# A new tail, spread row work, shorter routing, and a reordered SBUF layout in a fused three-layer fp32 kernel

### What is the reference?

```python
def hierarchical_moe(h, w_group, b_group, w_expert, b_expert, w_gate, w_up, w_down):
    group_probs = softmax(t @ w_group + b_group)            # 4 groups
    g_p, g_idx = top_k(group_probs, 1)
    in_group = (t @ w_expert + b_expert) of the group g_idx  # 8 experts each
    e_p, e_idx = top_k(softmax(in_group), 2)
    weights = g_p * e_p / sum(e_p)
    for e in range(32):
        hid = silu(t @ w_gate[e]) * (t @ w_up[e])            # 1024 -> 512
        y = y + combine[:, e:e + 1] * (hid @ w_down[e])      # 512 -> 1024
    return y

x = x + hierarchical_moe(rms_norm(x, norm_ffn_g), ...)
return rms_norm(x, final_norm_g)
```

### Which lines change?

It has four parts. (1) Layout in SBUF: the ring and xT keep their places; behind them now come skT, lnrow, smallw and the arena, and only then the constants con, colp and rowS. The allocator starts at byte 16481 of a partition, so the ring begins at 16512, a multiple of 128; before, con (9256 bytes) and colp (1012 bytes) stood ahead of smallw and the arena, and these began at no multiple of 128. (2) Routing: the other groups' logits are lowered by 1e30 and the top eight are taken of all 32, in place of picking out the group's eight; the expert tables are worked out ahead of the sorted columns' low parts. (3) The row numbers and weights are worked out in seven pieces, in blocks 3 to 10, and the turned places are taken in block 12. (4) Tail: the rows of the last two blocks come from one-hot products, and the gathers wait for 33 stored blocks in place of 34; the last block's hidden values are turned between the two halves of the down product before it, into buffers of their own, and the second half of the tokens is summed in PSUM, its x added by an identity product.

```diff
@@ -146,20 +146,20 @@
     xT_at = -(-nc.sbuf_base // 32) * 32
     xT = nc.alloc_sbuf_tensor("xT", [P, KD, T], F32)
     xT_r = nc.alloc_sbuf_tensor_at("xT_rounded", [P, KD * T], F32R, offset=xT_at)
-    con = nc.alloc_sbuf_tensor("con", [P, NCONST], F32)
-    colp = nc.alloc_sbuf_tensor("colp", [P, NCOLS + 8 * len(NORM_COLS)], F32)
+    skT = nc.alloc_sbuf_tensor("skT", [P, 8, NKEYS], F32)
+    lnrow = nc.alloc_sbuf_tensor("lnrow", [P, 2, D], F32)
     smallw_at = -(-nc.sbuf_base // 32) * 32
     smallw = nc.alloc_sbuf_tensor("smallw", [P, NSMALL], F32)
     smallw_r = nc.alloc_sbuf_tensor_at("smallw_rounded", [P, NSMALL], F32R, offset=smallw_at)
-    skT = nc.alloc_sbuf_tensor("skT", [P, 8, NKEYS], F32)
-    lnrow = nc.alloc_sbuf_tensor("lnrow", [P, 2, D], F32)
-    rowS = nc.alloc_sbuf_tensor("rowS", [P, 1188], F32)
     arena_at = -(-nc.sbuf_base // 32) * 32
     arena = nc.alloc_sbuf_tensor("arena", [P, 23784], F32)
     rounded = nc.alloc_sbuf_tensor_at("rounded", [P, 23784], F32R, offset=arena_at)
+    con = nc.alloc_sbuf_tensor("con", [P, NCONST], F32)
+    colp = nc.alloc_sbuf_tensor("colp", [P, NCOLS + 8 * len(NORM_COLS)], F32)
+    rowS = nc.alloc_sbuf_tensor("rowS", [P, 1188], F32)
     ps = nc.alloc_psum_tensor("ps", [P, 8, 512], F32)
...
-    fo = A(8704, TT, D)
-    y_rows = [A(1024 * n, D) for n in range(4)]
-    LAST_ROW = float((BLOCKS - 1) * P)
-    in_last, of_last = [skT[:, tt, :] for tt in range(TT)], [skT[:, 2 + tt, :] for tt in range(TT)]
-    iota_last, hit_last, kept = skT[:, 4, :], skT[:, 5, :], skT[:, 6, 0:4]
-    kept_w = skT[:, 6, 4:8].rearrange("p (a n) -> p a n", a=TT)
+    y_rows = [A(12288 + 1024 * n, D) for n in range(4)]
+    fo = A(16384, TT, D)
+    m_last = A(18432, D)
+    h_hi_last, h_lo_last = xT_r[:, 0:512], xT_r[:, 1024:1536]
+    LAST_ROW = float((BLOCKS - 2) * P)
+    in_last = [skT[:, 2 * tt:2 * tt + 2, :].rearrange("p a n -> p (a n)") for tt in range(TT)]
+    of_last = [[skT[:, 4 + 2 * tt + n, :] for n in range(2)] for tt in range(TT)]
+    iota_last, hit_last, kept = rowS[:, 0:2 * P], rowS[:, 2 * P:4 * P], rowS[:, 4 * P:4 * P + 4]
+    kept_w = rowS[:, 4 * P + 4:4 * P + 8].rearrange("p (a n) -> p a n", a=TT)
+    ROWS_BANKS = ((0, 2), (4, 5))
...
-        def down(b):
+        def down(b, units=range(4)):
+            last_block = b == BLOCKS - 1
+            hh, hl = (h_hi_last, h_lo_last) if last_block else (h_hi, h_lo)
+            banks = (1, 3) if last_block else (6, 7)
             pe.wait_ge(S("mo_h_lo"), b + 1)
-            if b > 0:
+            if b > 0 and not last_block:
                 pe.wait_ge(S("mo_out"), b)
-            for i in range(4):
+            for i in units:
                 m = UNIT_NO["down", b, i]
                 pe.wait_ge(S("mo_lo"), m + 1)
                 q = slice(i * P, (i + 1) * P)
                 for h in range(2):
                     c = slice(512 * h, 512 * h + 512)
-                    last = three_passes(pe, bank(6 + h), (h_hi[:, q], h_lo[:, q]),
+                    last = three_passes(pe, bank(banks[h]), (hh[:, q], hl[:, q]),
                                         (w_hi[m % NUNIT][:, c], w_lo[m % NUNIT][:, c]), i == 0, i == 3)
                 last.then_inc(S("mo_used"), 1)
...
         def rows_of_last():
 
 
-            pe.wait_ge(S("mo_out"), BLOCKS)
             pe.wait_ge(S("last_places"), 1)
+            pe.wait_ge(S("mo_out"), BLOCKS - 1)
             for tt in range(TT):
                 for h in range(2):
-                    last = pe.matmul(bank(2 * tt + h), of_last[tt], m_out[:, 512 * h:512 * h + 512], start=True, stop=True)
+                    pe.matmul(bank(ROWS_BANKS[tt][h]), of_last[tt][0], m_out[:, 512 * h:512 * h + 512], start=True, stop=False)
+                for h in range(2):
+                    if tt == 0:
+                        pe.wait_ge(S(("mo_out", "last_places")[h]), (BLOCKS, 2)[h])
+                    last = pe.matmul(bank(ROWS_BANKS[tt][h]), of_last[tt][1], m_last[:, 512 * h:512 * h + 512],
+                                     start=False, stop=(tt == 0))
+                if tt == 1:
+                    pe.wait_ge(S("rows_known"), 2)
+                    for h in range(2):
+                        last = pe.matmul(bank(ROWS_BANKS[tt][h]), ident, xtok[:, tt, 512 * h:512 * h + 512],
+                                         start=False, stop=True)
                 last.then_inc(S("last_rows"), 1)
 
         for b in range(BLOCKS):
             if b > 0:
                 pe.wait_ge(S("mo_x_hi"), b)
                 pe.wait_ge(S("mo_x_lo"), b)
-            if b == 4:
+            if b == 12:
                 turn_last_places()
             hidden(b, 0)
             hidden(b, 1)
@@ -3071,9 +3087,11 @@
                 turn_hidden(b - 1)
             hidden(b, 2)
             hidden(b, 3)
-            if b > 0:
+            if 0 < b < BLOCKS - 1:
                 down(b - 1)
+        down(BLOCKS - 2, range(2))
         turn_hidden(BLOCKS - 1)
+        down(BLOCKS - 2, range(2, 4))
         down(BLOCKS - 1)
         rows_of_last()
...
             split_hi(act, UNIT_NO["down", BLOCKS - 1, i])
-        take_rows(BLOCKS - 2)
+        hidden_hi(BLOCKS - 1)
         for i in range(2, 4):
             split_hi(act, UNIT_NO["down", BLOCKS - 1, i])
-        hidden_hi(BLOCKS - 1)
-        take_rows(BLOCKS - 1)
+        take_rows(BLOCKS - 2)
+        act.wait_ge(S("mo_used"), down_done(BLOCKS - 1))
+        act.copy(m_last[:, 0:512], bank(1)).then_inc(S("mo_out"), 1)
...
-        link(dve.tensor_tensor(oh_g, g_eq, along(g_mx, 4), ALU.is_equal))
-        link(dve.tensor_tensor(prod, rl[:, :, 4:36].rearrange("p a (g e) -> p a g e", g=4), along(oh_g, 8), ALU.mult))
-        link(dve.tensor_reduce(ing, prod.rearrange("p a g e -> p a e g"), AXX, ALU.add))
-        for tt in range(TT):
-            last = dve.max(v8[:, tt, :], ing[:, tt, :])
+        for tt in range(TT):
+            last = dve.tensor_scalar(oh_g[:, tt, :], g_eq[:, tt, :], g_mx[:, tt:tt + 1], NEG, ALU.not_equal, ALU.mult)
         link(last)
-        for tt in range(TT):
-            last = dve.max_index(i8[:, tt, :], v8[:, tt, :], ing[:, tt, :])
+        e4 = rl[:, :, 4:36].rearrange("p a (g e) -> p a g e", g=4)
+        link(dve.tensor_tensor(e4, e4, along(oh_g, 8), ALU.add))
+        for tt in range(TT):
+            last = dve.max(v8[:, tt, :], rl[:, tt, 4:36])
...
         link(dve.tensor_tensor(before, upto, cnt, ALU.subtract))
-        for k in range(KD):
-            dve.wait_ge(S("xs_hi"), k + 1)
-            dve.scalar_tensor_tensor(xs_lo[:, k, 0:2 * T], bank(SORT_BANKS[k]), col("g_ffn", k),
-                                     xs_hi[:, k, 0:2 * T].bitcast(F32), ALU.mult, ALU.subtract).then_inc(S("xs_lo"), 1)
-        for m in range(4, 8):
-            split_lo(dve, m)
         dve.tensor_copy(tab[:, 0:32], before)
...
         dve.tensor_copy(tab_i[:, 0:35], tab[:, 0:35]).then_inc(S("tables"), 1)
+        for k in range(KD):
+            dve.wait_ge(S("xs_hi"), k + 1)
+            dve.scalar_tensor_tensor(xs_lo[:, k, 0:2 * T], bank(SORT_BANKS[k]), col("g_ffn", k),
+                                     xs_hi[:, k, 0:2 * T].bitcast(F32), ALU.mult, ALU.subtract).then_inc(S("xs_lo"), 1)
+        for m in range(4, 8):
+            split_lo(dve, m)
...
-        def weights_and_rows():
+        def token_weights():
...
                 for m in ahead[1:]:
                     split_lo(dve, m)
+                if b == 3:
+                    token_weights()
+                if b == 4:
+                    late_rows()
+                if b == 5:
+                    rows_in_blocks()
+                if b in (6, 7):
+                    rows_of_choice(b - 6)
+                if b in (8, 9):
+                    places_in_last(b - 8)
+                if b == 10:
+                    gathered_rows()
                 hidden_lo(b)
-            if b == 1:
-                weights_and_rows()
-            if b == 4:
+            if b == 12:
                 dve.wait_ge(S("rt_mm"), 4)
-                dve.tensor_copy(skT[:, 2:4, :], bank(5, TT, P)).then_inc(S("last_places"), 1)
+                dve.tensor_copy(skT[:, 4:8, :], bank(5, 4, P)).then_inc(S("last_places"), 1)
         gated(BLOCKS - 1)
-        for i in range(4):
+        for i in range(2):
             split_lo(dve, UNIT_NO["down", BLOCKS - 1, i])
         hidden_lo(BLOCKS - 1)
+        for i in range(2, 4):
+            split_lo(dve, UNIT_NO["down", BLOCKS - 1, i])
...
             dve.wait_ge(S(("first_rows", "second_rows")[tt]), 32)
-            for n in range(2):
-                link(dve.scalar_tensor_tensor(xtok[:, tt, :], y_rows[2 * n + tt], kept_w[:, tt, n:n + 1], xtok[:, tt, :],
-                                              ALU.mult, ALU.add))
-        for tt in range(TT):
-            row, tmp = xtok[:, tt, :], lnst8[:, tt, :]
-            add_to_x(dve, S("last_rows"), tt, (2 * tt, 2 * tt + 1))
-            dve_tile_moments(dve, row, tmp)
```

(111 more changed lines are left out.)

### What does the profiler show before the change?

One profiled execution on the slowest core, in us unless ns is written; L12 is line 12 of the kernel. 1 busy time (PEld: TensorE's weight loads), 2 busy tenths in 40 slices (PEclk: granted clock), 3 DMA queues, 4 the chain that ended last, 5 costly groups with the idle time before them and its releaser, 6 DMA issues.

```text
span 3066.7 us, 42775 instructions
## 1 busy us (share of the span) xinstructions
PE 2974.0 (97%) x17645; PEld 2499.0 (81%) x17645; DVE 2219.0 (72%) x3434; ACT 1529.3 (50%) x1777; POOL 60.1 (2%) x93
## 2 busy tenths in 40 slices
PE   9899999999999999999999999999999899999997
PEld 7786999999888876699999988887547578888885
DVE  3844698776676677389877666667723699999997
ACT  3320445665455431144566544443122478888885
POOL 0000000000000000000000000000000000000000
PEclk9797999999999999999999999999999999999998
DMA  6002466777987843356677898773243399999995
GB/s 261 28 1 104 158 242 212 255 266 277 372 302 269 290 164 120 137 185 231 228 255 255 316 343 302 278 264 115 99 158 138 121 382 400 392 398 394 400 391 226
DMA packets 113650, 746.09 MB, mean 243 GB/s; under 512 B 9216, under 2 KB 44336, under 8 KB 50736
## 3 DMA queue, kind: packets, MB, share of 16 engines
q1 hardware_dynamic: 98432, 641.79, 56.6%
q10 hardware_dynamic: 7840, 72.11, 5.6%
q0 software_dynamic: 7184, 29.45, 2.5%
HBM read 655.23 MB, written 88.08 MB: 242 GB/s over the span
## 4 chain that ended last, share of the span: by engine, by line
PE 88%; DVE 8%; DMA 2%; ACT 2%; issue 1%; ACTq 0%; SPq 0%; POOL 0%; POOLq 0%; DVEq 0%
PE ps L1481 21%; PE ps L1482 21%; PE ps L1483 21%; PE ps L406 8%; PE ps L391 4%; PE ps L1562 2%; PE ps L399 2%; PE ps L734 1%; PE ps L2775 1%; DMA gate_table<-arena 1%; DVE rounded L1732 1%; DVE ring_rounded L1732 1%; DMA arena<-hidden_table 1%; PE ps L3029 0%; PE ps L1527 0%
## 5 line engine op out<-in xcount | busy, mean ns | idle before, releaser
L1481 PE MATMUL ps<-rounded 128*128 128x256 f32 (+1 forms) x2224 | 752.1, 338 | 10.1 <-DVE rounded L1732 5.9
L1482 PE MATMUL ps<-rounded 128*128 128x256 f32 (+1 forms) x2160 | 723.9, 335 | 0.0
L1483 PE MATMUL ps<-rounded 128*128 128x512 f32 (+1 forms) x2128 | 721.5, 339 | 0.0
L2963 DVE TENSOR_TENSOR rounded<-ring,rounded 128x1024 fp32r<-128x1024 f32 x420 | 486.3, 1220 | 24.3 <-ACT rounded L2958 22.1
L1481 PEld LDWEIGHTS ps<-rounded 128*128 128x128 f32 x2224 | 423.7, 191 | 55.6 <-issue 11.3
L1482 PEld LDWEIGHTS ps<-rounded 128*128 128x128 f32 x2160 | 411.6, 191 | 40.5
L1483 PEld LDWEIGHTS ps<-rounded 128*128 128x128 f32 x2128 | 405.7, 191 | 43.5
L2958 ACT CAST rounded<-ring 128x1024 fp32r<-128x1024 f32 x420 | 408.8, 1048 | 8.1 <-DMA ring<-in_moe_dram 4.3
L1851 DVE TENSOR_TENSOR rounded<-ring,rounded 128x1024 fp32r<-128x1024 f32 x256 | 313.6, 1225 | 84.0 <-ACT rounded L1670 83.9
L1670 ACT CAST rounded<-ring 128x1024 fp32r<-128x1024 f32 x256 | 268.3, 1049 | 145.0 <-PE ps L1483 128.2
L1483 PE MATMUL ps<-rounded,ring_rounded 128*128 128x256 f32 x1120 | 316.1, 282 | 0.0
(11 more groups left out here) (621 smaller groups left out, 4483.6 us busy)
## 6 DMA issues: line engine op xcount, KB each, us to landing
ring<-in_peer_dram SPq DMA_DIRECT2D x256, 1024.0 KB, 5.5
ring<-in_moe_dram SPq DMA_DIRECT2D x105, 2048.0 KB, 11.4
ring<-in_wfix_dram SPq DMA_DIRECT2D x38, 2048.0 KB, 8.1
hidden_table<-ring ACTq DMA_DIRECT2D x32, 1024.0 KB, 4.1
gate_table<-arena ACTq DMA_DIRECT2D x16, 2048.0 KB, 11.6
arena<-gate_table SPq DMA_DIRECT2D x32, 1024.0 KB, 8.1
arena<-hidden_table SPq DMA_DIRECT2D x32, 1024.0 KB, 10.2
expert_rows<-lnrow POOLq DMA_DIRECT2D x34, 512.0 KB, 6.6
```

Of the source, the lines that this page charges most:

```text
L1481: pe.matmul(dst, lh, rh, start=start, stop=False, **kw)
L1482: pe.matmul(dst, lh, rl_, start=False, stop=False, **kw)
L1483: return pe.matmul(dst, ll, rh, start=False, stop=stop, **kw)
L2963: dve.tensor_tensor(w_lo[m % NUNIT], unit_raw(m), w_hi[m % NUNIT].bitcast(F32), ALU.subtract)\
```

### How fast was the old version?

| what | value |
|---|---|
| median of three runs | 3071.05 us (3067.72 to 3071.36) |
| the profiled execution's own time | 3068.52 us |
| its span | 3066.7 us |
| mean granted TensorE clock | 0.979 |
| TensorE busy | 2974.0 us, 97% |
| VectorE busy | 2219.0 us, 72% |
| ScalarE busy | 1529.3 us, 50% |
| TensorE busy, 2480 to 3036 us | 556.00 of 556 us |
| VectorE busy, 2480 to 3036 us | 507.98 of 556 us |
| TensorE busy, 3036 to 3067 us | 12.05 of 31 us |

### What happened to the run time?

The kernel now needs 0.77% less time.

The changed kernel took 3045.21 us (median of 4 runs, 3043.77 to 3046.92) against 3069.39 us (3065.3 to 3071.36) for the kernel before: a ratio of 0.9923, with a 95% interval of 0.9906 to 0.994. That is 24 us less. The span of its profiled execution is 3042.0 us (before: 3066.7), the mean granted TensorE clock 0.982.

A forecast was written before the change was run, and what follows sets the result against it. TensorE was taken to bound the kernel from first expert block to last, the loads just ahead. Start, end and layout gave 3071 - 9 - 9 - 4 = 3049 us, range 3032 to 3063.

The forecast's parts named there:

- The start of the blocks: Start of the expert blocks: table work hidden, routing shorter, row work in pieces; together about 9 us less.
- The first step: Ahead of the expert blocks: hiding VectorE's table work wins about 2.5 us, the shorter routing about 1.5 us more.
- The second step: Early expert blocks: weights and rows in pieces over eight blocks fit VectorE's slack, so about 5.5 us go.
- The end: Behind the expert blocks: gather (6.35 us) hidden, TensorE's 4.6 us wait for the last hidden block gone; about 9 us less.
- The layout: Products with xT's columns as weights: shared alignment may make them fast; 4 us counted, an even chance of 8.
- The strongest way to the other side: Two PEER stages: moved arena slows its products from 0.2267 to 0.2333, costing 20 us; 3078 us; chance of slower overall 0.07.

### Why was the prediction right?

**The outcome.** The kernel became 24 us faster (3069.39 to 3045.21 us; ratio 0.9923, interval 0.9906 to 0.994), where 22 us had been forecast, as the sum of 9 at the start of the expert blocks, 9 at the end and 4 for the layout. The main cause is that waits at the two ends of the expert blocks are gone, while TensorE is busy without a gap between them, before as after (540 of the 540 us from 2480 to 3020 us). At the start TensorE had waited 2.2 and 4.2 us for VectorE; at the end it had waited 4.6 us while the gather of the rows, behind the last store, held up the final sum. Between the two profiled executions the start gave 3.0 + 6.3 us and the end 10.1 us. With the old order around the last block put back alone the kernel took 3051.35 us, with the row work put back in one piece 3051.15 us, and with the gathers put back behind the rows of block 33 3058.73 us. The first of these and the last are not to be added, since both waits lie side by side.

**The start of the blocks: predicted 9, measured 3.0 + 6.3.** The first step was that the tables and the longer routing, 2.5 and 1.5 us, lie on the chain ahead of block 1. From the last product of the cross attention to the first turning (transposition of a block's hidden values) it became 3.0 us less. With the tables put back alone it was 43.9 us, against 41.5 in the changed kernel and 44.6 before: 2.4 us for the tables, as read from the chain, and about 0.6 us for the routing, not 1.5. The routing did save 1.1 us up to the first sort product (15.9 us from the last product of the cross attention before, 14.8 after). But the sort's 32 products then took 0.5 us more, since fourteen of them in place of eleven came at the low clock, 0.43 us apart.

The second step was that the row work in one piece costs a wait of 4.2 us and some products at half clock, 5.5 us in all, and that pieces of it cost nothing. The distance between the turnings on either side of it was 5.8 us above the others in the kernel before. Put back, it brought a wait of 4.19 us and 7.3 us in all. The 6.3 us of the whole stretch are thus this 5.8, less 0.2 for the dearer turning of places below, and 0.8 of the layout's: with all of the change but the layout the stretch became 5.6 us shorter. VectorE is busy 92% of the blocks (497.38 of 540 us in the changed kernel), so it had about 1.4 us free in each block of 17.2. The eight pieces are 0.6 to 1.3 us of VectorE's work each, and TensorE waited for none of them. Turning four tiles of places in block 12 in place of two in block 4 costs TensorE 0.45 us (17.62 against 17.17), where the two cost 0.21 (17.45 against 17.24).

**The end: predicted 9, measured 10.1.** The step was that two waits end together: the gather behind the stored rows, and the 4.6 us for the last hidden block with products at 0.43 us behind it. Both had to go. From the turning of block 33 to the end it was 42.9 us before and 32.8 after, and 32.9 without the new layout. With only the last block's order put back it was 38.9, and with only the gathers put back late 46.6. The other 4.0 us, between 42.9 and 38.9, belong to the earlier gathers and the new final sum together; the old tail with early gathers was not run. In the new tail TensorE's ten fp32 row products, 8.6 us, have taken the place of the gather, and they are what the end now hangs on.

**The layout: predicted 4, measured about 3, by another mechanism.** The step was an even chance that shared alignment brings the distance of products with xT's columns as weights from 0.2333 down to 0.2267 us, worth 8 us. That did not happen: the products of a block came 0.2324 us apart in place of 0.2333 at best, products within the arena stayed at 0.2267, and a block became 17.17 us in place of 17.24 at best. Over 32 blocks this is at most 2.2 us; the changed kernel's profiled execution had 17.23 us in nearly half of them, and that of the layout alone in all but one. The layout alone, timed, gave 3.1 us (ratio 0.999, 0.9981 to 0.9998). The term's size was near by luck, and its reason was wrong. Where the 3.1 us arise is open: the traces place only up to 2.2 us in the blocks and 0.3 to 1.3 us between 1171 us and the last product of the cross attention. The strongest way to the other side, that the moved arena makes its own products slower, did not come true either. Its figure did not add up as written: 3071 - 18 + 20 is 3073 us, and the 5 us more for delays of the loads, up to 3078, had no row behind them.

In the second PEER stage the layout took with one hand what it gave with the other. The first part became 1.8 us shorter (559.8 in place of 561.6 us, in the kernel with the layout alone) and the part behind it 1.5 us longer (356.8 in place of 355.3). What holds that second part up was not isolated; the loads are a candidate, at a DMA share of 0.80 there (0.59 in the first part), but that is only argued. That the pairing of alignments, and not the place itself, sets the last nanoseconds was not tried.

**What was not forecast.** Of the 24.7 us between the two profiled spans 5.3 us lie ahead of the experts, where only the layout differs. They are mostly the difference of two executions: the same mark lay at 2404.3 and 2399.5 us in two traces with the old layout and between 2399.0 and 2403.2 us in six with the new, and all but 1.3 us of such differences had arisen by 1171 us. The other three stretches make 19.4 us, about 1 of it the layout's within the blocks; with the rest of the layout's 3 that is about 21 us, inside the measured interval of 18 to 29. The times say the same: all of the change but the layout gave 18.0 us and the layout alone 3.1, 21 in all. So the forecast of 22 us met the change's own worth, and some 3 of the 24 us are probably chance.

On the distance of products, the Trainium skill, TensorE: Matmul & The Clock Gate, section Back-to-back issue gap, gives, for the isolated gap of a matmul, the number of columns at 2.4 GHz and about 2.5 ns more, an estimate of 215.8 ns for 512 columns; for a sustained stream of weight loads and matmuls it gives about 131 ns. The trace agrees with neither: these products on rounded fp32, each with its own weight load, came 226.7 to 233.3 ns apart. The measurement decides, and the excess of 11 to 18 ns over the first figure depends on the buffers.

### What carries over to other kernels?

When one engine goes without a gap through the middle, look at its two ends: here each wait of more than 4 us was paid in full and once more in slow products behind it, the wait of 2.2 us almost only in full. Side work of a nearly full engine was free in pieces smaller than that engine's slack per block, and cost most of its length in one piece. Before a mark that moved is put down to a change, look at the same mark in other executions of the unchanged part.

### What did the runs show of the hardware?

- After a wait of 4.2 to 4.6 us TensorE's products of 512 columns came 0.43 us apart, at a granted clock of 0.50, the lower level of 1.2 GHz. The number of slow products did not follow the length of the wait: six (4.21 us) and twelve (4.61 us) in the kernel before, fourteen (4.19 us) with the row work put back in one piece, six (4.61 us) with the last block's old order put back. So the cost behind such a wait varied between 1.4 and 2.9 us. After a wait of 2.24 us one product took 0.31 us, and the next were at full pace.
- Products of three passes on 512 columns came 0.2267 us apart with both operands in the arena, in either layout, and 0.2333 with weights from xT or smallw in the old layout. In the new layout these took 0.2324 us in three executions and 0.2333 in two (a block of 17.17 or 17.23 us), and the changed kernel's execution went from the one to the other in the middle of the blocks. What decides between the two was not found.
- In the changed kernel's profiled execution ScalarE waited 37.0 us for the loads in the blocks (1.8 before) and TensorE not once, at a DMA share of 0.97:

```profile
ACT rounded L2960 <- DMA ring<-in_moe_dram: 37.0, 26, 2.4
```

The split is ahead of TensorE by enough to take such waits of at most 2.4 us. They are not the change's: the other six executions, five of them with the new layout, had 2.2 to 7.3 us of them. Whether much shorter blocks would find the loads in their way was not tried.
